# Moving weight splits, one reciprocal and a tail copy in a transformer-stack kernel

## The diff under test

Four places are changed. In the even layer, ScalarE writes `w_hi` of half 9 at the end of item 15 and no longer at the end of item 16, and VectorE writes its `w_lo` at the end of item 16, after the softmax peaks of that item, and no longer ahead of them. The reciprocal of the `g_ckv` norm goes from item 6 of VectorE, between the index weighting and the forget gate, to the start of item 7; half 4 is split on VectorE at the end of item 6. In the last pair of `glu_mlp` (`old and not new`), ScalarE writes the last chunk of `f_hi` ahead of the split instead of after it. That split, on ScalarE and on VectorE, covers 2048 columns in place of 768; the units of `down` end at column 2816, so that the further 1280 columns hold data that no matmul reads.

```diff
-E_SPLIT = {5: [4], 7: [5], 9: [6], 11: [7], 13: [8], 16: [9, 10, 11], 18: [12], 20: [13], 22: [14], 24: [15], 25: [16],
+E_SPLIT = {5: [4], 7: [5], 9: [6], 11: [7], 13: [8], 15: [9], 16: [10, 11], 18: [12], 20: [13], 22: [14], 24: [15], 25: [16],
            27: [17]}
-E_LOW_SPLIT = {5: [3], 6: [4], 8: [5], 10: [6], 11: [7], 13: [8], 17: [10, 11], 19: [12], 21: [13], 23: [14], 25: [15],
+E_LOW_SPLIT = {5: [3], 6: [4], 8: [5], 10: [6], 11: [7], 13: [8], 16: [9], 17: [10, 11], 19: [12], 21: [13], 23: [14], 25: [15],
                26: [16]}
@@ ScalarE, glu_mlp, pair
-                    if old and not new:
-
-                        act.wait_ge(u_product[layer], i * 4 + n)
-                        hi(g, g // 2 % 2, i * 16 + 16 * (g // 4 + 1), D_FF2 - HALF)
                     if old:
 
                         act.wait_ge(u_drained[layer], i * 4 + n)
                         act.activation(f_hi[:, bass.ds(i * 4 + (n - 1), 1), :], tmp[:, 3 - j:4 - j, :], ACT.Copy,
                                        scale=SF).then_inc(p_hi_ready[layer], 1)
+                    if old and not new:
+
+                        act.wait_ge(u_product[layer], i * 4 + n)
+                        hi(g, g // 2 % 2, i * 16 + 16 * (g // 4 + 1))
@@ VectorE, even layer
                     weigh(0)
                     weigh(1)
-                    invert("g_ckv")
                     forget_middle()
                 if n == 7:
+                    invert("g_ckv")
                     forget_last()
                     r = scale_there("g_ckv")
...
                 if n == 8:
                     decay_parts()
-                if n == 16:
-                    split(2 * u0 + 9)
                 if n in E_SCORES:
                     even_peak(E_SCORES[n])
@@ VectorE, glu_mlp, pair
                         g = 2 * u0 + n + 3
-                        lo(g // 2 % 2, g % 2, i * 4 + (g + 1), HALF if new else D_FF2 - HALF)
+                        lo(g // 2 % 2, g % 2, i * 4 + (g + 1))
```

## The computation

```python
def second_block(x, ...):
    for layer in range(DEPTH):                      # DEPTH = 2
        h = rmsnorm(x, attn_norm[layer])
        if layer % 2 == 0:
            proj = h @ w_in_even[i]
            fq, fk, fv, ff, dq, ckv, dkr, iq, ik, iw = jnp.split(proj, split_points, axis=-1)
            log_f = jax.nn.log_sigmoid(ff + b_fox_f[i])
            fox_out = fox_attention(fq, fk, fv, log_f)
            c_kv = rmsnorm(ckv, g_ckv[i])
            ...
            o_lat = dsa_attention(q_lat, q_rope, c_kv, k_rope, iq, ik, iw, dsa_topk)
            dsa_out = jnp.einsum('bshr,rhv->bshv', o_lat, w_uv[i])
            x = x + jnp.concatenate([fox_out, dsa_out], -1) @ w_out_even[i]
        else:
            ...
        x = x + conv_glu_ffn(rmsnorm(x, ffn_norm[layer]), w_up[layer], conv_w[layer], conv_b[layer], w_down[layer])
    return rmsnorm(x, final_norm)

def conv_glu_ffn(x, w_up, conv_w, conv_b, w_down):
    h = x @ w_up
    g, u = h[..., :D_FF_2], h[..., D_FF_2:]         # D_FF_2 = 2816
    g = causal_depthwise_conv3(g, conv_w) + conv_b
    return (jax.nn.silu(g) * u) @ w_down
```

## The kernel as it stood

| | before |
|---|---|
| time, median of 3 runs | 1193.83 us (1193.0 to 1194.8) |
| profiled execution, its own time | 1194.8 us |
| its span | 1192.8 us |
| granted TensorE clock, mean | 0.993 |
| TensorE matmul busy | 1157.5 us, 97% |
| VectorE busy | 861.1 us, 72% |
| ScalarE busy | 682.6 us, 57% |
| GpSimd busy | 213.6 us, 18% |
| chain that ended last | PE 76%, DVE 11%, ACT 5%, issue 3%, DMA 2%, POOL 2% |

### Its profile

One profiled execution on the slowest core, in us unless ns is written; L12 is line 12 of the kernel. 1 busy time (PEld: TensorE's weight loads), 2 busy tenths in 40 slices (PEclk: granted clock), 3 DMA queues, 4 the chain that ended last, 5 costly groups with the idle time before them and its releaser, 6 DMA issues.

```text
span 1192.8 us, 26672 instructions
## 1 busy us (share of the span) xinstructions
PE 1157.5 (97%) x10678; PEld 989.4 (83%) x10678; DVE 861.1 (72%) x1436; ACT 682.6 (57%) x1046; POOL 213.6 (18%) x166
## 2 busy tenths in 40 slices
PE   8999999999899999999999999999999999999997
PEld 7888888888667888888877778888887777888886
DVE  5977776754965877555688468888677665888775
ACT  6755666433656466433565576665655656666552
POOL 0000000000002000000032433554232333355400
PEclk9999999999999999999999999999999999999999
DMA  8423265555251355555333425554574334455452
GB/s 351 145 84 137 106 240 192 204 211 209 73 212 72 142 212 212 212 186 187 121 110 127 148 112 196 214 213 150 178 247 178 131 105 179 154 215 207 152 193 78
DMA packets 16635, 202.53 MB, mean 170 GB/s; under 512 B 1840, under 2 KB 3248, under 8 KB 3376
## 3 DMA queue, kind: packets, MB, share of 16 engines
q1 hardware_dynamic: 16560, 201.47, 46.5%
HBM read 200.42 MB, written 1.05 MB: 169 GB/s over the span
## 4 chain that ended last, share of the span: by engine, by line
PE 76%; DVE 11%; ACT 5%; issue 3%; DMA 2%; POOL 2%; DVEq 0%; ACTq 0%; SPq 0%; POOLq 0%
PE ps L663 20%; PE ps L665 19%; PE ps L664 19%; DVE w_lo L2198 3%; DMA staged<-weights 2%; PE ps L964 2%; ACT w_hi L1485 2%; POOL probs L2137 1%; PE ps L674 1%; PE ps L675 1%; PE ps L676 1%; PE ps L847 1%; PE ps L870 1%; PE ps L822 1%; PE ps L719 1%
## 5 line engine op out<-in xcount | busy, mean ns | idle before, releaser
L1485 ACT ACTIVATE w_hi<-staged 128x2048 f16<-128x2048 f32 (+4 forms) x190 | 350.3, 1859 | 185.4 <-PE ps L665 150.6
L2198 DVE SCALAR_TENSOR_TENSOR w_lo<-staged,w_hi 128x2048 f16<-128x2048 f32 (+4 forms) x190 | 422.1, 2236 | 30.3 <-ACT w_hi L1485 30.1
L663 PE MATMUL ps<-f_hi,w_hi 128*128 128x256 f16 x1596 | 435.1, 273 | 2.3 <-ACT qT L1564 1.1
L665 PE MATMUL ps<-f_hi,w_lo 128*128 128x256 f16 x1596 | 435.0, 273 | 0.0
L664 PE MATMUL ps<-f_lo,w_hi 128*128 128x256 f16 x1596 | 435.0, 273 | 0.0
L663 PE MATMUL ps<-x_hi,w_hi 128*128 128x256 f16 x912 | 249.0, 273 | 4.1 <-DVE x_lo L2228 2.9
L664 PE MATMUL ps<-x_lo,w_hi 128*128 128x256 f16 x912 | 248.6, 273 | 0.0
L665 PE MATMUL ps<-x_hi,w_lo 128*128 128x256 f16 x912 | 248.6, 273 | 0.0
L663 PEld LDWEIGHTS ps<-f_hi,w_hi 128*128 128x128 f16 x1596 | 156.1, 98 | 22.7 <-DVE tmp L2798 1.9
L664 PEld LDWEIGHTS ps<-f_lo,w_hi 128*128 128x128 f16 x1596 | 156.2, 98 | 18.5
L665 PEld LDWEIGHTS ps<-f_hi,w_lo 128*128 128x128 f16 x1596 | 156.2, 98 | 18.0
(11 more groups left out here) (321 smaller groups left out, 1616.9 us busy)
## 6 DMA issues: line engine op xcount, KB each, us to landing
staged<-weights SPq DMA_DIRECT2D x81, 2048.0 KB, 8.0
staged<-weights SPq DMA_DIRECT2D x16, 1408.0 KB, 6.2
staged<-weights SPq DMA_DIRECT2D x4, 1024.0 KB, 10.3
cst<-constants SPq DMA_DIRECT2D x1, 1031.5 KB, 9.7
h<-x_turned SPq DMA_DIRECT2D x1, 1024.0 KB, 7.3
out<-xn SPq DMA_DIRECT2D x8, 128.0 KB, 2.0
vec<-vectors SPq DMA_DIRECT2D x1, 732.0 KB, 5.3
cst<-constants SPq DMA_DIRECT2D x1, 193.5 KB, 12.8
```

The source lines that it names most:

```text
L663: pe.matmul(out, wh, xh[:, c, :], start=(c == 0), stop=False)
L665: last = pe.matmul(out, wl, xh[:, c, :], start=False, stop=(c == kc - 1))
L1485: act.activation(w_hi[:, s, o:o + n], staged[:, s, o:o + n], ACT.Copy, scale=SW).then_inc(hi_split, 1)
L2198: dve.scalar_tensor_tensor(w_lo[:, s, o:o + n], staged[:, s, o:o + n], SW, w_hi[:, s, o:o + n], ALU.mult, ALU.subtract).then_inc(lo_split, 1)
```

## On the chip

Change in run time: +0.68%.

The changed kernel takes 1201.8 us (median of 5 runs, 1199.56 to 1203.92) against 1193.0 us of the kernel before beside it (1192.56 to 1194.8). The ratio is 1.0068, 95% interval 1.0053 to 1.0085: 8.1 us slower (0.0068 x 1193), with an interval of 6.3 to 10.1 us.

What follows compares the result with a forecast made beforehand. The prediction took TensorE, busy for 97% of the span, to bound the kernel, so a delay counts only where TensorE waits. It summed 1.7 + 1.3 + 0.3 + 1.8 = 5.1 us onto 1193.8: 1198.9 us, range 1196.3 to 1200.6.

Steps and rivals of the forecast that it cites:

- That the change only adds waits: Whole kernel: no wait of TensorE that the change shortens, and four places where it makes one.
- The reciprocal of the `g_ckv` norm, 1.7 us: Even layer: moved behind the 2.29 us split, it makes TensorE's spreading matmul wait about 2.1 us; 1.7 counted after absorption.
- The split ahead of the drain of item 15, 1.3 us: Even layer, ScalarE: half 9's split delays this drain, which item 16's rotation matmul needs; 1.3 us more for TensorE.
- The late load behind half 9, 0.3 us: Even layer: `w_lo` and the load behind it end some 3.7 us later; softmax copy after the next split late, 0.3 us.
- The start of `down`, 0.9 us in each layer: Last split ends at 841.1 in place of 838.3, unit 0 near 840.3; unit 1 waits, 1.8 us for two layers.
- The strongest way to no loss: Even layer's delays fall into waits TensorE has anyway; only both `down` starts remain: 1195.6 us, within 0.2%; the same: 0.11.

## Review

### Why the prediction was wrong in size and right in direction

The main cause: the changed kernel is slower because TensorE, busy for 97% of the span, waits at five places for instructions that were moved or made longer on ScalarE and VectorE: for the reciprocal of the `g_ckv` norm, for the drains of items 15 and 18 on ScalarE, and at the start of `down` in each layer for the last split. Next to nothing of this comes back behind them. In the trace these waits move the end by 6.6 us, counted from the start of the even layer. The largest part is the move of half 9's split, which delays the two drains: 1.23 + 1.77 = 3.0 us. With this move alone undone the kernel took 1195.86 us, 1.0022 times the kernel before (interval 1.0005 to 1.0040), where the whole change measured 1201.8 us and 1.0068 (1.0053 to 1.0085).

**That the change only adds waits: right.** The prediction found no wait that the change shortens. The reciprocal's own delay is given back in part (0.8 us, below); apart from that the changed kernel gains nowhere more than 0.12 us from the even layer on, and four of the five added waits sit where the prediction put them, the start of `down` in both layers among them. The fifth, behind the late load, sits one instruction further on than it said.

**The reciprocal of the `g_ckv` norm, 1.7 us: right in place, too high.** It was put at 2.1 us of delay for TensorE, of which 0.4 us would be absorbed. Behind the 2.29 us split it made TensorE's spreading matmul wait 1.80 us, and the matmul of the decay sums, at 614.12 before and 614.80 after, was late by 0.68 + 1.39 = 2.07 us (the changed kernel's even layer had begun 1.39 us earlier). But more was absorbed. TensorE's wait of 0.74 us for the decay rows, which the kernel before had, was gone in the changed kernel, and 1.27 us stayed:

```profile
619.06 0.49 PE L1179 MATMUL ps<-kT,qT 64*128 64x128 f32 x4 [0.74 <-POOL xn L2153]
```

**The split ahead of the drain of item 15, 1.3 us: right.** ScalarE wrote half 9 from 647.24 on and drained item 15 at 649.04; TensorE waited 1.40 us, and the step was 1.23 us. With the split put back the drain was bound by TensorE again, and the step was gone.

**The late load behind half 9, 0.3 us: the step that failed.** The late load was foreseen, and the delay of the softmax copy behind the split; that was priced as the only thing behind it, at a few tenths. The copy itself ended 2.3 us later against the work around it (668.01, where 664.58 + 1.12 = 665.70 would have been on time), but TensorE first used it 2.06 us after its end in the kernel before, so the copy alone would have cost about 0.3 us, an estimate from these times. ScalarE's next instruction, the drain of item 18, was left out, and TensorE needs that drain for the rotation matmul of item 19, which comes ahead of its use of the copy. The measured chain: `w_lo` of half 9 ends at 657.26, the load is there when the split starts at 665.34, the split ends 1.9 us later, the copy and the drain follow, TensorE waits 1.92 us, and the step is 1.77 us, six times the 0.3 us. With this `w_lo` alone put ahead of the softmax peaks of item 16 again the split waited 1.04 us for its load and no longer 3.95 us, and the step was -0.01 us, though ScalarE still wrote the high part early. The Trainium skill, page "Trainium Architecture — The Big Picture", section "Inside one NeuronCore", says that each engine has its own instruction stream and that the engines synchronize only through semaphores. The trace agrees on the one stream of each engine: the drain had its data from TensorE in time and stood behind a split that waited 3.95 us for something else.

**The start of `down`, 0.9 us in each layer: right in place, too low.** It is 1.22 and 1.21 us, 0.6 us more in sum. The prediction counted from the moment at which VectorE began to add unit 0; from its own times, 841.1 and 840.3, that makes 0.8 us and not 0.9. TensorE needs the split earlier: its matmuls start every 0.11 us and overlap, the last one of unit 0 started at 842.82 in the changed kernel, so the next would have started at 842.93, and it started at 844.14, when `w_lo` had ended at 844.01. That is 1.21 us. With the last split narrow again, or ahead of the `f_hi` copy again, the wait was gone in both layers, so it takes the later start and the 1.34 us of longer `w_lo` together.

**The sum.** The predicted 5.1 us stand against five steps of 1.27 + 1.23 + 1.77 + 1.22 + 1.21 = 6.7 us. The late load is 1.5 us of the difference, the starts of `down` 0.6 us, and the reciprocal takes 0.4 us back. 1193.8 + 6.7 = 1200.5 us would have been just inside the range, so whether the measured time fell inside it hung also on the scatter of the runs. No trace shows the rest up to 1201.8 us. The interval of the slowdown, 6.3 to 10.1 us, holds 6.7 us. The changed kernel's three runs with a mean granted clock of 0.995 took 1199.6 to 1200.8 us, the three with 0.991 or 0.992 took 1201.8 to 1203.9 us, and against a straight line through the times of the kernel before over its mean granted clock all six lie 7.0 us higher in the mean.

**The strongest way to no loss, that TensorE's other waits in the even layer take the delays up: it didn't happen.** With only the even layer changed the steps came to 4.48 us, and at the end the kernel was 4.75 us behind, so that none was given back; the time was 1.0042 times that of before (1.0021 to 1.0062).

What stays open: why 0.12 us come back between the two GLUs, where the shift of other kernels moves by up to 0.3 us either way, and whether the time ahead of the even layer differs by more than chance. The code there is the same in all kernels.

### What to carry to other kernels

When a split or a load is moved on an in-order engine, follow every instruction that stands behind it up to the first one that TensorE waits for; the one that hurts may be two further on and have nothing to do with the data that was moved. Two edits that are each free can cost time together when they draw on the same slack, so subtract both from the one slack that the trace shows. Where single runs scatter, pair the same instructions of two traces and read the steps of the shift: five steps of 1.2 to 1.8 us were plain there, while the times of 10 runs alone did not tell a change of 2.3 us from none.

### What the runs showed of the hardware

The scatter of the times goes with TensorE's granted clock, in stretches that the change doesn't touch. The 25 runs of the kernel before that were timed beside the experiments took 1191.36 to 1199.07 us; the six with a mean granted clock of 0.995 took 1192.5 us in the mean, the three with 0.988 took 1198.9 us. A straight line through all 25 gives 0.8 us more for each 0.001 of clock that is missing. Against this line the ten runs of the changed kernel with half 9's split put back lie 3.4 us higher in the mean, the ten with only the last GLU pair changed 2.2 us, and the ten with only the even layer changed 4.1 us, where their traces show 3.5, 2.3 and 4.8 us from the even layer's start to the end. The steps themselves hold no difference of the clock: from 594 to 850 us and from 1125 to 1145 us, where the five waits lie, it was 1.00 in all eight traces. The stretches in the trace of the kernel with only the even layer changed, 350 to 370 us (busy of PE, PEld, DVE, ACT, POOL, granted clock, DMA share, GB/s):

```profile
350.00:355.00 5.00, 4.37 (x28) 2.97 (x27) 1.71 (x11) 1.90 (x9) 0.37 (x2) 1.00 0.00 0
355.00:360.00 5.00, 5.00 (x16) 2.59 (x14) 0.88 (x6) 2.52 (x9) 1.58 (x4) 0.73 0.01 3
360.00:365.00 5.00, 5.00 (x15) 3.13 (x15) 1.38 (x9) 1.88 (x6) 0.97 (x2) 0.50 0.01 2
365.00:370.00 5.00, 5.00 (x22) 3.69 (x21) 1.28 (x10) 2.01 (x7) 0.98 (x3) 0.75 0.00 0
```

The same stretches in the changed kernel; they lie ahead of the even layer, in code that is the same in both:

```profile
350.00:355.00 5.00, 5.00 (x27) 3.11 (x25) 2.60 (x11) 1.63 (x5) 0.00 (x0) 1.00 0.06 23
355.00:360.00 5.00, 4.37 (x25) 2.84 (x24) 1.12 (x8) 2.92 (x12) 0.97 (x2) 1.00 0.01 3
360.00:365.00 5.00, 5.00 (x25) 3.26 (x26) 1.81 (x13) 3.93 (x14) 2.37 (x6) 1.00 0.01 2
365.00:370.00 5.00, 5.00 (x25) 3.26 (x26) 1.75 (x8) 3.48 (x11) 1.52 (x3) 1.00 0.00 0
```

In the first trace the clock was at 0.50 of full speed, the lower level of 1.2 GHz, from 360 to 365 us, with 15 matmuls; in the second it stayed at 1.00, 2.4 GHz, with 25. In both TensorE had been idle for part of the time ahead of it, 4.37 us busy of 5 in one of the two stretches before. Paired with the kernel before, the first trace was 2.8 us ahead at 353 us and 1.8 us behind at 369 us, so this one stretch cost it 4.6 us. Its even layer began 1.79 us later than in the kernel before, that of the second 1.39 us earlier. The Trainium skill, page "TensorE: Matmul & The Clock Gate", section "Part 1: The HAM clock gate", names 1.2 and 2.4 GHz as the two states of the gate. The trace agrees, with 0.50 and 1.00.
